# Attention blocks in alternating lengths, the combined map in the second map's buffer, and finer stores, in a fused decoder layer

### What is the reference?

```python
# D_MODEL = SEQ = 2048, BATCH = 8, B_HEADS = 8, head: 2 maps of 128, values of 256
h = rmsnorm(x) * (1 + scale) + shift                   # scale, shift, gate from c
a_u, a_v, a_z, b_q, b_k, b_v, b_z, g_a, g_b = split(h @ w_in)
y_a = gmlp_branch(gelu(a_u), gelu(a_v), a_z, ...)      # 128x128 causal mixing
# branch B, for each block of 128 tokens and each head:
sc = q @ k.T * scale - slope * dist                    # two maps c = 0, 1, causal
p = softmax(sc)
w = p[0] - lam * p[1]
o = w @ v
y_b = rmsnorm(o) * (1 - lam_init) * silu(z)
m = sigmoid(g_a) * (y_a @ w_branch_a) + sigmoid(g_b) * (y_b @ w_branch_b)
x = rmsnorm(x + gate * (m @ w_out))
```

### What was edited?

The 16 token blocks of a head are taken in the order 0, 5, 1, 9, 2, 13, 3, 15, 4, 14, 6, 11, 7, 10, 8, 12. The combined map is written to the upper half of the second map's buffer instead of over the first map, and the waits that guarded the first map's buffer move with it. The values product of a block, and what follows it, goes from the second step after its scores to the third. Each block's turned result is stored alone, in another layout in memory, and read back in that layout by the merge. The gates that the last head fills in are stored by blocks of 512 tokens, each with its own semaphore.

```diff
+    Wb = [p[1][:, S:2 * S] for p in Eb]
-    ybst = [at("ybst%d" % i, [128, 2, 512], BF16, X + 90112 + 2048 * i) for i in range(2)]
+    ybst = [at("ybst%d" % i, [128, 2, 128], BF16, X + 90112 + 512 * i) for i in range(4)]
...
+    ORDER = [0, 5, 1, 9, 2, 13, 3, 15, 4, 14, 6, 11, 7, 10, 8, 12]
+    turn = {tt: i for i, tt in enumerate(ORDER)}
...
-                for s in range(NR + 2):
+                for s in range(NR + 4):
...
-                                               in_=Eb[R % 2][0][:, 0:n]).then_inc(s_wt[R % 2], 16)
-                    R = s - 1
+                                               in_=Wb[R % 2][:, 0:n]).then_inc(s_wt[R % 2], 16)
+                    R = s - 2
                     if 0 <= R < NR:
...
+                        sp.dma_start_transpose(out=ybst[R % 4][:], in_=yn[R % 2][:]).then_inc(s_yt[R % 2], 16)
+                    R = s - 3
+                    if 0 <= R < NR:
+                        h, tt = R // NT, ORDER[R % NT]
+                        sp.wait_ge(s_yt[R % 2], 16 * (R // 2 + 1))
+                        sp.dma_start(out=yb_d[tt, :, h * 256:(h + 1) * 256].rearrange("p (e t) -> p e t", e=2),
+                                     in_=ybst[R % 4][:]).then_inc(s_ybst[R % 4], 16)
...
-                    sp.dma_start(out=yb_s[tb][:], in_=ybTv[:, :, tb * 512:(tb + 1) * 512]).then_inc(s_yl[tb], 16)
+                    sp.dma_start(out=yb_s[tb][:], in_=yb_d[4 * tb:4 * tb + 4].rearrange("r p (k t) -> p r k t", k=DC)
+                                 ).then_inc(s_yl[tb], 16)
...
-                        if s < NR and b <= (s % NT) // 4:
+                        if s < NR and b <= ORDER[s % NT] // 4:
                             scores(s, c, b)
-                        if slot == 3 and 0 <= s - 2 < NR:
-                            weigh(s - 2)
+                        if slot == 1 and 0 <= s - 3 < NR:
+                            weigh(s - 3)
...
-                                        rhs=yb_s[tb][:, k, :], start=(k == 0), stop=(k == DC - 1))
+                                        rhs=yb_s[tb][:, :, k, :], start=(k == 0), stop=(k == DC - 1))
...
                     if 0 <= s - 1 < NR:
                         exponent(s - 1, 1)
+                    if 0 <= s - 3 < NR:
+                        o_square(s - 3)
                     if ns:
                         evac(ns[0])
                     if s < NR:
                         exponent(s, 0)
-                    if 0 <= s - 2 < NR:
-                        o_square(s - 2)
...
-                    if c == 0 and R >= 2:
-                        dve.wait_ge(s_wt[i], 16 * (R // 2))
                     for b in range(tt // 8 + 1):
...
+                        if c == 1 and b == 1 and R >= 2:
+                            dve.wait_ge(s_wt[i], 16 * (R // 2))
...
+                    if R >= 2:
+                        dve.wait_ge(s_wt[i], 16 * (R // 2))
-                    dve.scalar_tensor_tensor(out=Eb[i][0][:, 0:n], in0=Eb[i][1][:, 0:n], scalar=rr[:, i:i + 1], in1=Eb[i][0][:, 0:n],
+                    dve.scalar_tensor_tensor(out=Wb[i][:, 0:n], in0=Eb[i][1][:, 0:n], scalar=rr[:, i:i + 1], in1=Eb[i][0][:, 0:n],
...
-                        if tb == 0 and n_ >= 2:
-                            dve.wait_ge(s_gst[n_ % 2], 16 * (n_ // 2))
+                        if n_ >= 2:
+                            dve.wait_ge(s_g0[4 * (n_ % 2) + tb], 16 * (n_ // 2))
...
-                    if 0 <= s - 2 < NR:
-                        normed(s - 2)
+                    if 0 <= s - 3 < NR:
+                        normed(s - 3)
```

More of the change, by code:

```diff
@@ L55, in build_program @@
     yaT = nc.dram_tensor("yaT", [D, S], BF16, kind="Internal").ap()
-    ybT = nc.dram_tensor("ybT", [D, S], BF16, kind="Internal").ap()
+    yb_d = nc.dram_tensor("yb_d", [NT, 128, D], BF16, kind="Internal").ap()
     sgT = [nc.dram_tensor("sgT%d" % i, [D, S], BF16, kind="Internal").ap() for i in range(2)]
@@ L59, in build_program @@
     yaTv = yaT.rearrange("(k p) t -> p k t", p=128)
-    ybTv = ybT.rearrange("(k p) t -> p k t", p=128)
     mTv = mT.rearrange("(k p) t -> p k t", p=128)
@@ L116, in build_program @@
     lsum = at("lsum", [128, 2, 2], F32, X + 99904)
-    rl = at("rl", [128, 2, 2], F32, X + 99936)
+    rl = at("rl", [128, 4, 2], F32, X + 99936)
     rr = at("rr", [128, 2], F32, X + 99968)
@@ L151, in build_program @@
     ya_s = [at("ya%d" % i, [128, DC, 512], BF16, X + 16384 * i) for i in range(NB)]
-    yb_s = [at("yb%d" % i, [128, DC, 512], BF16, RH + 16384 * i) for i in range(NB)]
+    yb_s = [at("yb%d" % i, [128, 4, DC, 128], BF16, RH + 16384 * i) for i in range(NB)]
     sg_s = [[at("sg%d_%d" % (f_, i), [128, 1024], BF16, X + 65536 + 2048 * (2 * f_ + i)) for i in range(2)] for f_ in range(2)]
@@ L200, in build_program @@
         for c in range(2):
-            for b in range((R % NT) // 8 + 1):
+            for b in range(ORDER[R % NT] // 8 + 1):
                 piece[(R, c, b)] = len(piece)
@@ L287, in build_program @@
         s_y = sem("yb_normed")
-        s_ybst = [sem("yb%d_stored" % i) for i in range(2)]
+        s_ybst = [sem("yb%d_stored" % i) for i in range(4)]
         s_wsp = sem("spatial_landed")
@@ L308, in build_program @@
         s_gst = [sem("sg%d_stored" % i) for i in range(2)]
+        s_g0 = [sem("sgq%d_stored" % i) for i in range(8)]
         s_gsp = [sem("sgp%d_stored" % i) for i in range(8)]
@@ L429, in _ @@
                     load_x(tt)
-                for s in range(NR + 2):
+                for s in range(NR + 4):
                     R = s
                     if R < NR:
-                        n = (R % NT + 1) * 128
+                        n = (ORDER[R % NT] + 1) * 128
                         sp.wait_ge(s_w, R + 1)
@@ L438, in _ @@
                         sp.dma_start_transpose(out=wT[R % 2][:, 0:n].rearrange("p (j t) -> p j t", t=128),
-                                               in_=Eb[R % 2][0][:, 0:n]).then_inc(s_wt[R % 2], 16)
-                    R = s - 1
+                                               in_=Wb[R % 2][:, 0:n]).then_inc(s_wt[R % 2], 16)
+                    R = s - 2
                     if 0 <= R < NR:
-                        gq = R // 4
                         sp.wait_ge(s_y, R + 1)
[L444 to L468, removed]
+                        if R >= 4:
+                            sp.wait_ge(s_ybst[R % 4], 16 * (R // 4))
@@ new lines, in _ @@
+                    for n in step_groups(s) if s < NR else range(gnum[("G", 1, s - NR, 0)], gnum[("G", 1, s - NR, 0)] + 4):
+                        if groups[n][0] == "G":
+                            _k, sl, jj, tb = groups[n]
+                            n_ = 4 * sl + jj
+                            sp.wait_ge(s_gfd, ngf[n] + 1)
+                            sp.dma_start(out=sgT[0][n_ * 128:(n_ + 1) * 128, tb * 512:(tb + 1) * 512],
+                                         in_=gst[n_ % 2][:, tb * 512:(tb + 1) * 512]).then_inc(s_g0[4 * (n_ % 2) + tb], 16)
@@ L469, in _ @@
+                    if s == NR + 1:
+                        sp.wait_ge(s_S, NP_)
+                        sp.dma_start(out=wtmp[:], in_=w_sp.rearrange("g t s -> t g s")).then_inc(s_wsp, 16)
+                        sp.dma_start(out=tril[:], in_=c_tril).then_inc(s_wsp, 16)
+                        sp.dma_start(out=ident_f[:], in_=c_ident).then_inc(s_wsp, 16)
+                        sp.dma_start(out=BSt[:], in_=b_sp.partition_broadcast(128)).then_inc(s_wsp, 16)
                 for c in range(DC):
@@ L481, in _ @@
                     sp.dma_start(out=sgT[f_][r_ * 128:(r_ + 1) * 128, :], in_=gst[n_ % 2][:]).then_inc(s_gst[n_ % 2], 16)
-                for i in range(2):
-                    sp.wait_ge(s_ybst[i], 16 * (NB * H // 2))
+                for i in range(4):
+                    sp.wait_ge(s_ybst[i], 16 * (NR // 4))
                 for tb in range(NB):
@@ L490, in _ @@
                                      in_=gstp[q % 8]).then_inc(s_gsp[q % 8], 16)
-                    sp.dma_start(out=yb_s[tb][:], in_=ybTv[:, :, tb * 512:(tb + 1) * 512]).then_inc(s_yl[tb], 16)
+                    sp.dma_start(out=yb_s[tb][:], in_=yb_d[4 * tb:4 * tb + 4].rearrange("r p (k t) -> p r k t", k=DC)
+                                 ).then_inc(s_yl[tb], 16)
                 for i in range(2):
-                    sp.wait_ge(s_gst[i], 16 * 14)
+                    sp.wait_ge(s_gst[i], 16 * 10)
                 def load_sg(a):
@@ L563, in gain @@
                     if h:
-                        pool.wait_ge(s_y, NT * (h - 1) + tt + 1)
+                        pool.wait_ge(s_y, NT * (h - 1) + turn[tt] + 1)
                     pool.wait_ge(s_zop, 2 * m + 2)
@@ L568, in _ @@
                 pool.wait_ge(s_lam, 5)
-                for s in range(NR + 2):
+                for s in range(NR + 3):
                     if s >= 1:
@@ L576, in _ @@
                             load_part(pool, jnum[("KQ" if s % NT < 8 else "VZ", s // NT)] + 2, q)
-                    R = s - 2
+                    R = s - 3
```

(38 more changed lines are left out.)

### Where does the old version spend its time?

The page is one execution under the profiler, slowest core; times in us unless marked ns, Lnnn a source line. Parts: engine busy times, 40 slices in busy tenths (PEclk is TensorE's granted clock), DMA queues, the critical chain, the costliest instruction groups (busy, mean ns, idle before and its releaser), DMA issues.

```text
span 3230.5 us, 43801 instructions; the slowest of 8 cores (3215.1 to 3230.5 us)
## 1 busy us (share of the span) xinstructions
PE 2986.9 (92%) x15180; PEld 1431.3 (44%) x15180; DVE 1336.1 (41%) x1759; ACT 998.2 (31%) x1879; POOL 838.6 (26%) x1235
## 2 busy tenths in 40 slices
PE   0389999999998999989999999998999999999998
PEld 0244444444444444444444444443444444444443
DVE  1236877878696969681003222221000022121233
ACT  2354444544444444441225333331111100000011
POOL 0017263544546362610000000000000022222343
PEclk9999999999999999999999999999999999999999
DMA  9944444444454544345133242427763835356862
GB/s 301 290 105 60 74 77 71 73 72 72 70 78 67 75 68 77 66 94 106 27 40 46 41 71 46 72 47 182 121 107 81 206 77 106 79 106 125 207 218 113
DMA packets 433878, 324.33 MB, mean 100 GB/s; under 512 B 190464, under 2 KB 411008, under 8 KB 425088
## 3 DMA queue, kind: packets, MB, share of 16 engines
q0 software_dynamic: 185136, 109.10, 27.0%
q1 hardware_dynamic: 248528, 212.44, 22.9%
HBM read 329.89 MB, written 56.62 MB: 120 GB/s over the span
## 4 chain that ended last, share of the span: by engine, by line
PE 73%; DMA 8%; POOL 6%; issue 5%; DVE 5%; SPq 1%; ACT 1%; another core or an unknown queue 0%; POOLq 0%; DVEq 0%; ACTq 0%
PE psall L823 14%; PE psall L707 12%; PE psall L857 9%; PE psall L896 7%; PE psall L785 7%; PE psall L876 7%; PE psall L884 7%; PE psall L703 5%; DMA wch<-w_ada 4%; DMA wT<-Sb 3%; PE psall L747 3%; PE psall L735 2%; DVE Sb L1150 2%; DVE Sb L1166 1%; POOL tz L562 1%
## 5 line engine op out<-in xcount | busy, mean ns | idle before, releaser
L707 PE MATMUL psall<-hT,ring 128*128 128x512 bf16 x2560 | 643.5, 382 | 13.4 <-DMA ring<-w_in 5.6
L703 PE MATMUL psall<-ring,hT 128*128 128x512 bf16 x2048 | 484.4, 382 | 0.1
L823 PE MATMUL psall<-hT,ring 128*128 128x512 bf16 x2048 | 447.2, 379 | 1.1 <-ACT XY L1032 1.1
L707 PEld LDWEIGHTS psall<-hT,ring 128*128 128x128 bf16 x2560 | 247.1, 98 | 284.9 <-issue 20.8
L1150 DVE SCALAR_TENSOR_TENSOR Sb<-dist,psall 128x1024 f32<-128x1024 f32 (+7 forms) x384 | 336.6, 903 | 85.4 <-PE psall L735 55.9
L988 ACT ACTIVATE Sb<-Sb,nm 128x128 bf16<-128x128 f32 (+15 forms) x256 | 308.7, 1206 | 171.7 <-DVE nm L1154 170.8
L857 PE MATMUL psall<-hT,ring 128*128 128x512 bf16 x1536 | 336.7, 382 | 8.8 <-DVE scbB L1263 5.5
L1154 DVE TENSOR_REDUCE nm<-Sb 128x1 f32<-128x128 f32 (+15 forms) x256 | 329.2, 1286 | 27.1 <-DVE Sb L1150 0.9
L823 PEld LDWEIGHTS psall<-hT,ring 128*128 128x128 bf16 x2048 | 199.0, 98 | 235.7 <-issue 1.6
L703 PEld LDWEIGHTS psall<-ring,hT 128*128 128x128 bf16 x2048 | 200.3, 99 | 224.5 <-issue 6.9
L735 PE MATMUL psall<-kT,qT 128*128 128x512 bf16 (+3 forms) x640 | 223.1, 349 | 38.7 <-DVE Sb L1150 38.7
(11 more groups left out here) (113 smaller groups left out, 2876.8 us busy)
## 6 DMA issues: line engine op xcount, KB each, us to landing
wch<-w_ada SPq DMA_DIRECT2D x16, 2048.0 KB, 30.4
ring<-w_in POOLq DMA_DIRECT2D x224, 128.0 KB, 3.8
ring<-w_in POOLq DMA_DIRECT2D x20, 1024.0 KB, 19.2
ring<-w_in POOLq DMA_DIRECT2D x10, 2048.0 KB, 17.6
xt<-x SPq DMA_DIRECT2D x16, 1024.0 KB, 28.0
sg<-sgT SPq DMA_DIRECT2D x64, 256.0 KB, 4.2
xo<-x SPq DMA_DIRECT2D x16, 1024.0 KB, 6.6
y<-xo SPq DMA_DIRECT2D x16, 1024.0 KB, 7.8
```

What stands on the lines that cost most here:

```text
L703: ins = pe.matmul(p_, lhsT=hT[:, tb, k, r * 128:(r + 1) * 128], rhs=sl[:, k, :], start=(k == 0), stop=(k == DC - 1))
L707: ins = pe.matmul(p_, lhsT=sl[:, k, off:off + 128], rhs=hT[:, gr[3], k, :], start=(k == 0), stop=(k == DC - 1))
L823: ins = pe.matmul(p_, lhsT=slab[n % 2][:, k, off:off + 128], rhs=hT[:, 2 * hf + q % 2, k, :], start=(k == 0), stop=(k == DC - 1))
```

### How long did it take before?

| what | value |
|---|---|
| time of the profiled execution | 3232.08 us |
| its span (slowest core) | 3230.5 us |
| undisturbed time outside the profile | 3232.85 us |
| TensorE busy | 2986.9 us (92%) |
| VectorE busy | 1336.1 us (41%) |
| ScalarE busy | 998.2 us (31%) |
| GpSimd busy | 838.6 us (26%) |
| chain that ended last | PE 73%, DMA 8%, POOL 6%, issue 5%, DVE 5% |

### Faster or slower?

New time over old: 0.9871, so faster.

Two runs of the changed kernel took 3185.86 and 3205.82 us. The ratio of its time to that of the kernel before is 0.9871, with a 95% interval of 0.9821 to 0.992: about 42 us less.

What follows compares the result with a forecast made beforehand. In attention, late steps of a head were taken as bound by VectorE, early ones by TensorE. Waits of 38.7 + 28.1 = 67 us plus about 8 give 75, less 13: net 62 of 3232, so 3170 us, range 3142 to 3207.

Steps and rivals of the forecast that it cites:

- Alternation: Attention stage: alternating lengths leaves neighbouring steps at most 22 key blocks, 17.2 us of VectorE against 18.5 us of matmuls.
- The turn and the buffer: Attention stage: TensorE's 28.1 us wait for the turned map nearly vanishes, as does most of VectorE's 28.2 us.
- The term that was mis-sized: Attention stage: TensorE's whole 38.7 us wait for biased scores saved, with 13 us given back for a nearly full VectorE.
- Clock and gates: About 8 us saved from the lower clock after TensorE's gaps and from the last gates' buffers.
- The other side: Attention stage: VectorE's waits for long exponentials give 128 us of new waits against 75 saved, about 3285 us; slower: 0.05.

### Why was the prediction right, and where a term of it was not?

**The main cause of the measured 1.3%.** TensorE waits less in the attention stage, and runs there at the full clock. All of the gain lies in this stage: from the first scores to the first matmul of the branch projections it took 1264.0 to 1273.0 us on cores 0 to 3 before, and 1221.2 to 1221.7 us after, while the median span fell from 3222.7 to 3182.9 us. On the slowest core before, TensorE's waits up to there were 75.1 us in sum, and on core 2 after 37.5 us; with the lower clock, of which more below, that is 47 of the 51 us between these two cores. The largest part is TensorE's wait for the turned map at the values product: 28.1 us on the slowest core before, 14.8 to 20.9 us on the other seven, and none after. The product a step later took it away: with the product back in the second step and the rest kept, the wait was 46.5 us and the kernel took some 23 us more. But the later product does not shorten the kernel by itself: with the blocks in rising order and the rest kept, TensorE did not wait for the turn either, yet it waited 73.5 us for biased scores, more than for scores and turn together before (38.7 and 28.1 us), and the kernel took 1.0084 times the time of the kernel before. Alternation and the separate buffer are what kept the saved wait from coming back as another.

**The turn and the buffer.** The prediction said that a product one step later and a separate place for the combined map would take away the waits of TensorE and of VectorE for the turn. Both went, 28.1 and 28.2 us to nothing. The parts need each other: with the map written over the first map again, and the rest kept, VectorE waited 172.9 us for the turn and the kernel took 1.0102 times the time of the kernel before.

**Alternation.** The prediction said that late steps of a head were bound by VectorE and that neighbours of at most 22 key blocks would not be. The runs bear that out: with the blocks in rising order and the rest kept, the wait for scores was 73.5 us instead of 34.4, at the end of each head. Nearly equal totals before and after had hidden this. The 38.7 us before were waits at the end of a head, where VectorE was behind; the 34.4 us after are other waits, at about four steps of each head. The Trainium skill says in its page "Perfetto Trace Analysis", section Optimization Strategy, that where the most-contended engine changes over time, interleaving those regimes may improve performance; these runs agree, by the 73.5 us against 34.4.

**The term that was mis-sized.** The prediction counted the whole wait for biased scores, 38.7 us, as saved and gave back 13 us, because VectorE would stand at some 93% in the second half of a head: a net 25.7 us. Measured, this wait fell by 4.3 us, to 34.4 us, and what was left of it did not come from a full VectorE. With the combined map moved behind the second map's bias and row maximum on VectorE, its work unchanged, the wait for scores fell to 2.4 us and the kernel to 0.9737 of the time before. The cause is the order within a long step: two pairs of PSUM banks hold the scores, and the bias that frees one stood behind a row maximum of 2.29 us and the combined map of the block before. Counting VectorE's work by the step was right for whether it can keep up, and could not show which instruction holds a bank. That the time still fell inside the range is partly luck: the range allowed any saving from 25 to 90 us, and the lower clock and the gates gave more than their term.

**Clock and gates.** The prediction took 8 us for the lower clock after the gaps and for the last gates' buffers. The lower clock cost TensorE about 9.8 us in the attention stage before and nothing after (an estimate from windows of 5 us on the slowest core before and on core 2 after: the time TensorE was busy, times what the granted clock lacked of 1.00). The 4.1 us for which a projection waited on the gates' activation before are gone. Together that is some 14 us. The gates' stores and the new layout of the turned result were not run by themselves.

**The other side.** It was to come from VectorE waiting for each long exponential. VectorE did wait more for it, 22.5 us in 40 places against 8.4 us in 8, but TensorE got none of the 128 us of new waits that were feared from it: its wait for scores was 34.4 us in all. In the gap that the trace shows step by step, no exponential was waited for.

### What carries over to other kernels?

When long and short steps alternate, the sum of an engine's work over two steps tells whether it can keep up, but the order of its instructions in the long step decides whether it does: put first what frees a buffer that the busiest engine needs next. Parts of a change can need each other: with the old order or the old buffer put back, the rest of this change was slower than the kernel before (1.0084 and 1.0102 times its time), so price the pipeline with all parts and not part by part. A wait that is removed can come back under another name, so compare an engine's waits in sum. A wait whose total is unchanged may be a new wait, so look at where it stands before concluding that a part did nothing.

### What was not expected of the hardware?

A gap on TensorE can cost more than its length. In the kernel with rising order, a wait of 2.0 us was followed by a stretch in which the granted clock stood at 0.50; 11 matmuls of the values product took 2.55 us there, where the changed kernel took 1.69 us for 14 of them at 1.00. Not every such gap did this: of 26 waits of 1.97 to 2.68 us in that kernel, 19 were followed by 0.50 and 7 were not. After the waits of the changed kernel's attention stage, of which the longest was 1.7 us, the clock stayed at 1.00. The Trainium skill's page "TensorE: Matmul & The Clock Gate", section What's actually happening, gives two levels, 1.2 and 2.4 GHz; the 0.50 and 1.00 of these windows agree.

A second wait in front of an instruction was not free on VectorE. The combined map, which got one on the turn, stood 24.4 us behind the small operation before it (128 times, 0.19 us each). In the kernel before it was 15.1 us (0.12 us each), and with that wait taken off again 14.9 us. The second wait cost some 9 us of VectorE's time in the stage; whether any of it reached TensorE was not run.
